# FFN1's gate and up products in two halves of 256 tokens

**Trace summary.** How to read it: one execution, slowest core, us unless ns; L and a number is a source line. 1 busy time by engine, 2 the same in 40 slices (tenths; PEclk the granted TensorE clock), 3 DMA queues, 4 the chain that set the end, 5 groups by cost and what they waited for, 6 DMA issues and landing times.

```text
span 656.2 us, 6755 instructions; the slowest of 8 cores (631.9 to 656.2 us)
## 1 busy us (share of the span) xinstructions
PE 625.9 (95%) x2828; PEld 459.4 (70%) x2828; DVE 309.0 (47%) x364; ACT 185.8 (28%) x240; POOL 122.3 (19%) x75
## 2 busy tenths in 40 slices
PE   6799999999999999999999989949999999999995
PEld 6578888888888888888888767727854885344432
DVE  4846545353535353535353597799833210211102
ACT  5434312231223122312231364601633211120111
POOL 4699990000000000000000072084000000000000
PEclk8899999999999999999999999978999988888886
DMA  8992323231313131322232473740999999999000
GB/s 226 308 318 76 128 65 128 65 128 64 128 65 129 65 128 65 128 65 64 66 127 65 128 213 123 242 128 4 299 337 343 341 345 328 323 348 340 6 1 16
DMA packets 18161, 106.09 MB, mean 162 GB/s; under 512 B 2769, under 2 KB 3921, under 8 KB 6098
## 3 DMA queue, kind: packets, MB, share of 16 engines
q1 hardware_dynamic: 18128, 105.65, 49.3%
q10 hardware_dynamic: 2, 0.00, 0.0%
HBM read 105.38 MB, written 0.26 MB: 161 GB/s over the span
## 4 chain that ended last, share of the span: by engine, by line
PE 89%; DVE 7%; DMA 1%; ACT 1%; issue 1%; SPq 0%; DVEq 0%; ACTq 0%
PE bank L1239 20%; PE bank L1241 20%; PE bank L1240 20%; PE bank L1246 17%; PE bank L1258 5%; DVE n_lo L864 2%; DMA w_raw<-in_weights 1%; PE bank L1371 1%; PE bank L1349 1%; DVE qd_lo L1092 1%; DVE w_lo L848 1%; PE bank L1281 1%; PE bank L1355 1%; PE bank L1322 1%; PE bank L1312 1%
## 5 line engine op out<-in xcount | busy, mean ns | idle before, releaser
L1239 PE MATMUL bank<-n_hi,w_hi 128*128 128x512 f32 x384 | 152.8, 398 | 10.5 <-DVE w_lo L1211 7.5
L1241 PE MATMUL bank<-n_hi,w_lo 128*128 128x512 f32 x384 | 151.6, 395 | 0.0
L1240 PE MATMUL bank<-n_lo,w_hi 128*128 128x512 f32 x384 | 151.4, 394 | 0.0
L848 DVE TENSOR_TENSOR w_lo<-w_raw,w_hi 128x2048 fp32r<-128x2048 f32 (+1 forms) x43 | 97.7, 2274 | 41.2 <-ACT w_hi L458 41.2
L458 ACT ACTIVATE w_hi<-w_raw 128x2048 fp32r<-128x2048 f32 (+1 forms) x43 | 80.1, 1867 | 78.8 <-PE bank L1241 73.4
L1239 PEld LDWEIGHTS bank<-n_hi,w_hi 128*128 128x128 f32 x384 | 73.2, 191 | 28.3 <-DVE n_lo L864 6.5
L1241 PEld LDWEIGHTS bank<-n_hi,w_lo 128*128 128x128 f32 x384 | 73.2, 191 | 15.5
L1240 PEld LDWEIGHTS bank<-n_lo,w_hi 128*128 128x128 f32 x384 | 73.1, 190 | 15.6 <-issue 0.5
L1239 PE MATMUL bank<-h_hi,w_hi 128*128 128x512 f32 x176 | 68.6, 390 | 1.7 <-issue 1.7
L1240 PE MATMUL bank<-h_lo,w_hi 128*128 128x512 f32 x176 | 68.5, 389 | 0.0
L1241 PE MATMUL bank<-h_hi,w_lo 128*128 128x512 f32 x176 | 68.5, 389 | 0.0
(11 more groups left out here) (201 smaller groups left out, 691.3 us busy)
## 6 DMA issues: line engine op xcount, KB each, us to landing
w_raw<-in_weights SPq DMA_DIRECT2D x94, 1024.0 KB, 15.3
hT<-in_xT SPq DMA_DIRECT2D x4, 512.0 KB, 8.6
w_raw<-in_weights SPq DMA_DIRECT2D x4, 256.0 KB, 9.9
memT_raw<-in_memT SPq DMA_DIRECT2D x1, 1024.0 KB, 28.1
w_raw<-in_weights SPq DMA_DIRECT2D x2, 512.0 KB, 4.0
mem_raw<-in_mem SPq DMA_DIRECT2D x1, 1024.0 KB, 14.6
const<-in_constants SPq DMA_DIRECT2D x1, 416.5 KB, 15.2
out_yT<-y SPq DMA_DIRECT2D x1, 256.0 KB, 2.6
```

The lines of the kernel that those rows point to most:

```text
L848: dve.tensor_tensor(w_lo[s][:, 0:w], w_raw[s][:, 0:w], w_hi[HI_SLOT[n]][:, 0:w].bitcast(F32), ALU.subtract).then_inc(w_lo_dve, 1)
L1239: pe.matmul(dst, w[0], x[0], start=first, stop=False)
L1240: pe.matmul(dst, w[0], x[1], start=False, stop=False)
L1241: return pe.matmul(dst, w[1], x[0], start=False, stop=last)
```

**Starting point.**

- measured times: 658.41 and 680.67 us, median 669.54
- the profiled execution's own time: 657.98 us
- its span (first to last instruction, slowest core): 656.2 us; the cores lie at 631.9 to 656.2
- TensorE matmuls busy: 625.9 us, 95% of the span
- TensorE weight loads busy: 459.4 us, 70%
- VectorE, ScalarE, GpSimd busy: 309.0, 185.8, 122.3 us
- share of TensorE in the chain that ended last: 89%

**Computes.**

```python
h = x + 0.5 * swiglu_ffn(rms_norm(x), w_gu, w_down)       # FFN1
h = h + hybrid_mixer(rms_norm(h), ...)                     # convolution and differential attention
h = h + memory_cross_attention(rms_norm(h), rms_norm(mem), ...)
h = h + 0.5 * swiglu_ffn(rms_norm(h), ...)                 # FFN2
return rms_norm(h)

def swiglu_ffn(x, w_gu, w_down):
    g, u = split(x @ w_gu, 2)
    return (silu(g) * u) @ w_down
```

**Modification.** For every tile but the first, each of the two sums is computed for tokens 0 to 255 and then for tokens 256 to 511. Both halves run through the 8 blocks of the contraction, with `start` on the first and `stop` on the last, and write their own columns of the same bank. `M` is 256. The semaphore is raised after the second half, as it was after the whole sum. Tile 0 and all other products are as they were. The weights of a block are loaded for each of the two halves.

```diff
-                    order = ([(k, j) for k in range(DC) for j in range(2)] if i == 0
-                             else [(k, j) for j in range(2) for k in range(DC)])
-                    for k, j in order:
-                        if i == 0 and j == 0:
+                    order = [(k, j) for k in range(DC) for j in range(2)]
+                    for j in range(2) if i else ():
+
+                        for half in range(2):
+                            cols = slice(half * M, (half + 1) * M)
+                            for k in range(DC):
+                                last = product(bank[:, 2 * b + j, cols], w_cols(n, k * 2 * P + j * P),
+                                               (n_hi[:, k, cols], n_lo[:, k, cols]), k == 0, k == DC - 1)
+                        last.then_inc(w_used if j else gate_sum, 1)
+                        if i == 1 and j == 0:
+                            spread(0, 4)
+                    for k, j in order if i == 0 else ():
+                        if j == 0:
                             pe.wait_ge(xg_lo_done, k + 1)
                             if k % 2 == 0:
                                 pe.wait_ge(w_lo_dve, k // 2 + 1)
@@
                         if k == DC - 1:
                             last.then_inc(w_used if j else gate_sum, 1)
-                            if i == 1 and j == 0:
-                                spread(0, 4)
```

**Outcome.** Change in run time: +2.0%.

The changed kernel took 675.27 us in the median of 13 runs; the kernel before, measured beside it, 659.29 us in the median of 10. The medians lie 16.0 us apart. The ratio is 1.0199, with a 95% interval of 1.014 to 1.0259: about 13 us longer, with 9 to 17 us inside the interval. The interval holds 1.02, so the change made the kernel slower, but whether by more than 2% is not decided.

A forecast was written before the change was run, and what follows sets the result against it. The prediction took TensorE to bound FFN1: 1008 cuts at 13.2 ns make 13.3 us, less up to a microsecond absorbed, so about 12.5 us on 658 us. It forecast 671 us, 8 times in 10 between 654 and 690.

The forecast's parts named there:

- TensorE alone sets the time of FFN1: From 60 to 330 us TensorE is busy for all 270.00 us, VectorE 126.52 us and DMA 0.28.
- The predicted distance of half-size matmuls: Gate and up matmuls of 256 columns: 106.7 ns plus 13 ns, about 120 ns each, 240 for two against 226.5.
- the cost comes with every cut matmul: In 21 FFN1 tiles, 1008 matmuls are split in two, each adding 13.2 ns, 13.3 us in all.
- the pace of loads: Attention's 128-column matmuls start 0.11 us apart, the floor that weight loads set; halves at about 120 ns lie just over it.
- The strongest way to the other side: The 13 ns goes with the columns: 113 ns at 256, cut costs nothing, kernel stays at 658 us; no separate chance given.
- The absorbed microsecond: In FFN1's first tiles TensorE waits 3.5 us for low parts of weights; a slower TensorE may absorb a microsecond of that.
- the 13 ns belong to each matmul whatever it streams: Gate and up matmuls: 226.5 ns less 213.3 for 512 columns leaves some 13 ns per matmul, if that part is fixed.
- the other case: The 13 ns is not fixed but goes with the token columns, giving 113 ns at 256 columns and no loss.
- nearly equal chances to less and more than 2%: Whole kernel: within 2% 0.50, slower by over 2% 0.47, faster by over 2% 0.03.

**Why the prediction was right, and where its reading was too simple.**

The main cause: the change gives TensorE 1008 more matmuls, each with its own weight load, for the same token columns, and TensorE had no idle time where they stand. A matmul of 512 token columns took 226.6 ns and one of 256 takes 119.9 ns, so two halves cost 13.2 ns more than one whole; 1008 x 13.2 ns = 13.3 us. Cores at the same granted clock took 14.2 us more (633.5 to 647.7 us), and the kernel 1.99% more, with 1.4% to 2.6% in the 95% interval. What the 14.2 us have above 13.3 lies within the scatter of the cores.

- That TensorE alone sets the time of FFN1 was right. Both kernels keep it busy for all of 270 us from 60 to 330 us, at a granted clock of 1.00. On every core, the stretch from the first to the last high-part matmul of FFN1's down product grew by 11.0 to 11.2 us, of which the 17 gate/up tiles within it account for 17 x 48 x 13.2 ns = 10.8, and what follows it took 252.3 us before and 252.4 after on a core at a granted clock of 0.98.
- The predicted distance of half-size matmuls, 106.7 ns for the columns and 13 ns beside them, was right: 119.9 ns measured against 120 forecast. The Trainium skill ("TensorE: Matmul & The Clock Gate", section "Back-to-back issue gap") says that in a stream of loads and matmuls the spacing is set by both. The trace agrees in kind: the gap that this section of the Trainium skill states for an isolated matmul, N / 2.4 + 2.5 ns, gives an estimate of 215.8 ns for 512 columns, and these streams, with a load for each, measured 226.6 ns. The sustained figures that the same section of the Trainium skill states for such a stream, about 81 ns at 128 columns and 131 ns at 512, differ from the 109 to 111 and 226.6 ns measured here, and the measurement decides.
- That the cost comes with every cut matmul, wherever it stands, was right. With only the up sums cut (504 more matmuls) the kernel was 7.9 us longer than before on cores of one clock, and the stretch between those down matmuls 5.8 us longer instead of 11.0, near to half. With the two halves of each load issued one right after the other, so that none accumulates on the columns just written, the pairs still took 0.24 us, and the kernel was 0.7 us shorter than with the halves apart; the two matmuls left whole in each sum account for 1.1 us less (84 x 13.2 ns).
- That the pace of loads, about 110 ns, is a floor just under the 120 ns was right. With the same number of matmuls cut at column 384 instead of 256, those of 128 columns took 109 to 111 ns for 53.3 ns of columns, and the kernel was 46.9 us longer than with equal halves. With weight loads of 64 columns instead of 128, the other half of the gate and up columns left out, they took 60.0 ns, so the 0.11 us are not a least distance of any two matmuls but go with the weight columns. That it is the load, and not the rows of the bank that a matmul writes, which are halved along with it, is argued and not shown. The Trainium skill ("TensorE: Matmul & The Clock Gate", section "LDWEIGHTS (loading the stationary operand)") gives a load P / 1.2 ns for P columns, from which one estimates 107 ns for 128 and 53 ns for 64. The distances agree with it for 128 columns, with 109 to 111 ns, and don't contradict it for 64, with 60.0 ns; the records of the loads themselves last longer, 188 to 192 ns and 134 ns.
- The strongest way to the other side, that the 13 ns shrink with the token columns and the halves cost nothing, did not happen: 13.3 ns were left at 384 columns and 13.2 at 256.
- The absorbed microsecond is not borne out. The forecast took about a microsecond off the 13.3 us, because TensorE waits for the low parts of weights early in FFN1. This wait fell from 3.5 to 2.6 us between the slowest cores, and rose from 2.7 to 3.8 us between two others; its median over eight cores went from 2.65 to 2.4 us. The cores of one clock show 14.2 us of loss, none of the 13.3 missing, though their scatter is as large as the term.
- What was too simple is that the 13 ns belong to each matmul whatever it streams. For loads of 128 weight columns it held from 256 to 512 token columns. With loads of 64 weight columns, the part beside the token columns was 6.7 ns at 256 token columns (113.3 ns in all, and 13.1 us less for the kernel with halves), but 13.5 ns at 384 and 16.7 ns at 512. With loads that short the whole matmuls were slower (230 ns for 226.6), and cutting them in two gained 3.3 us instead of losing 13.3. So the price of a cut is a matter of the load and the stream together. The term came out right for this kernel, in which the cut matmuls all have loads of 128 columns; none of the rows behind the forecast shows that the 13 ns stay at 256 columns, and it had named the other case.
- The forecast of 671 us is the 658 us of one run before and 12.5 us. The medians measured are 659.29 and 675.27 us. That the forecast gave nearly equal chances to less and more than 2% was fitting: the interval of 1.4% to 2.6% leaves it open.

Left open: what the 13.2 ns are within TensorE, and why the part beside the columns does not fall with the load's size behind 384 or 512 token columns. A contraction of fewer than 128 rows, other sizes of load, and a matmul without a load of its own were not tried, nor was the load's size parted from the rows written.

**What to carry to other kernels.**

Where TensorE is never idle, price a change of matmul shape by the distance of two starts at each shape, not by the columns or by the duration of one: here 226.6 ns for 512 and 119.9 ns for 256 columns, so each cut in two costs 13.2 ns and the number of cuts gives the loss. Find in the same trace the shortest distance that a stream of loads keeps (0.11 us here with 128 weight columns), for below it shorter matmuls cost far more. Take these distances at the load size that the kernel has: with half the weight columns the same cut gained 3.3 us.

**What the runs showed of the hardware that was not expected.**

- Halving the weight columns of a load made a 256-column matmul shorter (119.9 to 113.3 ns), left one of 384 columns as it was (173.3 and 173.5 ns), and made one of 512 longer (226.6 to 230 ns).
- The distance also depends on what came before. The first whole matmuls after a stretch of halves start up to 0.24 us apart, where 226.6 ns is their steady distance, and the first of 384 columns after a stretch of 128-column ones is followed after 0.23 us, where the steady distance is 173.3.
